# A hybrid encoder block on eight cores: accumulator banks by turns, the dense fill reordered, pads cleared by VectorE, and both value products of a unit ahead of its dense products

### What does this kernel compute?

```python
def mixer_layer(x, norm_g, w_in, w_pool, pool_scale, rpb, meta_bias, w_out):
    h = rms_norm(x, norm_g)
    proj = h @ w_in
    u, g_pool, q, k, v, g_na = jnp.split(proj, splits, axis=-1)      # 1024 columns each
    pool_out = pool_mixer(u, w_pool, pool_scale) * jax.nn.silu(g_pool)
    na_out = neighborhood_attention(q, k, v, rpb, meta_bias) * jax.nn.silu(g_na)   # 16 heads of 64
    return x + jnp.concatenate([pool_out, na_out], axis=-1) @ w_out

# neighborhood_attention: real tokens form a grid 64 wide; a query sees 8 rows x 16 columns and 16 meta tokens
        s_grid = jnp.einsum('bqhd,bkqjhd->bhqkj', q_r, k_r) * scale + bias
        s_meta = jnp.einsum('bqhd,bmhd->bhqm', q_r, km) * scale + mbias
        p = jax.nn.softmax(jnp.concatenate([s_meta, s_grid], axis=-1), axis=-1)
        return einsum(p_m, vm) + einsum(p_g, v_r)
```

### Which lines change?

In stage two, both value products of unit u-1 now stand directly behind the scores of unit u, ahead of both dense products. Banks 6 and 7 are taken by turns by value products, lone dense products and second dense products; a first dense product of two still goes to bank 0. VectorE's normalisation of the second head moves from behind the unit's last multiplication to behind part A's. The fill list gives each tile other products: pool products of a chunk come earlier, and two of the tile's own chunk end most tiles. The value loads of the next tile move from behind the tile's second unit to behind its fourth in the load queue. Clearing the unused cells of the weights when a four-query tile begins (`rezero`) moves from GpSimd to VectorE. In stage one, the key products of the last chunk have 288 columns instead of 384, and 32 columns of meta keys are copied and stored instead of 128.

```diff
-    fill = {0: zg(0, 0, 6) + qg(1) + zg(0, 6), 1: zg(1, 0, 4) + qg(2) + zg(1, 4, 6), 2: zg(1, 6) + zg(2, 0, 2) + qg(3) + zg(2, 2, 4),
-            3: zg(2, 4) + zg(NCH, 0, 2) + zg(3, 0, 4), 4: zg(3, 4, 6) + qg(4) + zg(3, 6)}
-    for t in range(5, 12):
-        fill[t] = zg(t - 1, 0, 4) + qg(t) + zg(t - 1, 4, 6)
-    fill[12] = zg(10, 6) + zg(11) + zg(9, 6)
+    fill = {0: zg(0, 0, 6) + qg(1) + zg(0, 6), 1: zg(1, 0, 6) + qg(2) + zg(1, 6), 2: zg(2, 0, 4) + qg(3) + zg(2, 4, 6),
+            3: zg(2, 6) + zg(NCH, 0, 2) + zg(3, 0, 6), 4: zg(3, 6) + qg(4), 5: zg(4, 0, 6) + qg(5) + zg(5, 0, 2)}
+    for t in range(6, 12):
+        fill[t] = zg(t - 1, 2, 6) + qg(t) + zg(t, 0, 2)
+    fill[12] = zg(10, 6) + zg(11, 2) + zg(9, 6)
     fill[13] = [f for c in (8, 7, 6, 5, 4) for f in zg(c, 6)]
-    return fill
+    share = {t: [len(fill[t]) * (fc + 1) // 8 - len(fill[t]) * fc // 8 for fc in range(KC)] for t in fill}
+    share[4] = [2, 2, 2, 1, 1, 1, 1, 0]
...
+    def acc_bank():
+        st['acc'] = 1 - st['acc']
+        return 6 + st['acc']
+
+    def weighted(u, par):
+        bk.take(('pv', u, par), (acc_bank(),))
...
-        if t in (4, 13) and fc < 2:
-            work.append(('rezero', u))
-            sg.mark('p_zeroed', ('rz', u))
-        n = len(fill[t])
-        mine = fill[t][n * fc // 8:n * (fc + 1) // 8]
+        mine = fill[u]
         scores(u)
         exponentials(u, 'B')
         if left:
             evict(left)
+        if t in (4, 13) and fc < 2:
+            work.append(('rezero', u))
+            sg.mark('p_pads_zeroed', ('rz', u))
         weights(u, 'B')
         if u > 0:
             weighted(u - 1, 0)
+            weighted(u - 1, 1)
             norm(u - 1, 0)
         exponentials(u, 'A')
         weights(u, 'A')
+        if u > 0:
+            norm(u - 1, 1)
         exponentials(u, 'C')
...
         elif mine:
-            product(mine[0], YBANK)
+            product(mine[0], acc_bank())
             evict(mine[0])
-        if u > 0:
-            weighted(u - 1, 1)
-            norm(u - 1, 1)
...
             left = mine[1]
-            product(left, YBANK)
+            product(left, acc_bank())
...
-        if fc == 1:
+        if fc == 3:
             v_need(t + 1)
...
-                    N = 512 if ci < NCH else 384
+                    N = 512 if ci < NCH else 288
...
+                elif w[0] == 'rezero':
+                    u = w[1]
+                    dve.wait_ge(*at['pv', u - 2, 1])
+                    cells = PT[u % 2][:, :, 0:EDGE].rearrange('p a (c x) -> p a c x', c=6)
+                    dve.eng.memset(cells[:, :, :, 64:96], 0.0)
+                    dve.eng.memset(cells[:, :, :, 192:256], 0.0)
+                    dve.eng.memset(PT[u % 2][:, :, EDGE + 64:EDGE + 128], 0.0).then_inc(at['rz', u][0], 1)
```

More of the change, by code:

```diff
@@ L321 @@
 SBANK = {'B': 0, 'A': 2, 'C': 4}
-XBANK, YBANK, PBANK = 0, 6, 7
+XBANK = 0
 EDGE = 6 * 256
@@ L384, in fill_of @@
     qg = lambda c: [('q', c, fc) for fc in range(KC)]
-    fill = {0: zg(0, 0, 6) + qg(1) + zg(0, 6), 1: zg(1, 0, 4) + qg(2) + zg(1, 4, 6), 2: zg(1, 6) + zg(2, 0, 2) + qg(3) + zg(2, 2, 4),
-            3: zg(2, 4) + zg(NCH, 0, 2) + zg(3, 0, 4), 4: zg(3, 4, 6) + qg(4) + zg(3, 6)}
-    for t in range(5, 12):
-        fill[t] = zg(t - 1, 0, 4) + qg(t) + zg(t - 1, 4, 6)
-    fill[12] = zg(10, 6) + zg(11) + zg(9, 6)
-    fill[13] = [f for c in (8, 7, 6, 5, 4) for f in zg(c, 6)]
-    return fill
+    fill = {0: zg(0, 0, 6) + qg(1) + zg(0, 6), 1: zg(1, 0, 6) + qg(2) + zg(1, 6), 2: zg(2, 0, 4) + qg(3) + zg(2, 4, 6),
[3 more added lines that the diff above has]
+    fill[12] = zg(10, 6) + zg(11, 2) + zg(9, 6)
+    fill[13] = [f for c in (8, 7, 6, 5, 4) for f in zg(c, 6)]
+    share = {t: [len(fill[t]) * (fc + 1) // 8 - len(fill[t]) * fc // 8 for fc in range(KC)] for t in fill}
+    share[4] = [2, 2, 2, 1, 1, 1, 1, 0]
+    out = []
+    for t in range(NTL):
+        for n in share[t]:
+            out.append([fill[t].pop(0) for _ in range(n)])
+        assert not fill[t]
+    return out
 def second_stage(sg, bk):
     work = []
-    st = dict(us=0, qb=0)
+    st = dict(us=0, acc=0)
     k_free = {}
@@ L479, in weights @@
         sg.mark('p_ready', ('p', u, part))
-    def weighted(u, par, bank=PBANK):
-        bk.take(('pv', u, par), (bank,))
+    def acc_bank():
[3 more added lines that the diff above has]
+        bk.take(('pv', u, par), (acc_bank(),))
         work.append(('pv', u, par))
@@ L531, in second_stage @@
     for fc in range(KC):
-        product(('q', 0, fc), YBANK + fc % 2)
+        product(('q', 0, fc), 6 + fc % 2)
         evict(('q', 0, fc))
     for G in range(2):
-        meta(0, G, YBANK + G)
+        meta(0, G, 6 + G)
     fill = fill_of()
@@ L594, in second_stage @@
     norm(len(UNITS) - 1, 0)
-    weighted(len(UNITS) - 1, 1, YBANK)
+    weighted(len(UNITS) - 1, 1)
     norm(len(UNITS) - 1, 1)
@@ L889, in evict_keys @@
                 copy(dst[:, 4:8], src(4))
-                copy(KMs[:, fc, :], ps[:, 256:384]).then_inc(at['ev', 'K', ci, fc][0], 1)
+                copy(KMs[:, fc, 0:32], ps[:, 256:288]).then_inc(at['ev', 'K', ci, fc][0], 1)
         def evict_values(q, copy, w):
@@ L1386, in gpsimd_program @@
                     pool.eng.memset(PT[1][:], 0.0).then_inc(at['pt0',][0], 1)
[L1387 to L1393, removed]
                 elif w[0] == 'convert':
@@ L1421, in gpsimd_first @@
                     if ci == NCH:
-                        pool.eng.dma_start(out=km_d, in_=KMs[:]).then_inc(at['km',][0], 16)
+                        pool.eng.dma_start(out=km_d[:, :, 0:32], in_=KMs[:, :, 0:32]).then_inc(at['km',][0], 16)
                 elif w[0] == 'vstore':
```

### Where does the old version spend its time?

How to read it: one execution, slowest core, us unless ns; L and a number is a source line. 1 busy time by engine, 2 the same in 40 slices (tenths; PEclk the granted TensorE clock), 3 DMA queues, 4 the chain that set the end, 5 groups by cost and what they waited for, 6 DMA issues and landing times.

```text
span 1730.1 us, 39490 instructions; the slowest of 8 cores (1708.7 to 1730.1 us)
## 1 busy us (share of the span) xinstructions
PE 1650.5 (95%) x14632; PEld 850.6 (49%) x14632; DVE 960.3 (56%) x1985; ACT 734.0 (42%) x1259; POOL 154.8 (9%) x262
## 2 busy tenths in 40 slices
PE   7999999999997989999999979999999999999998
PEld 3444554444454555555555544444444444444443
DVE  5344454442465655666666536655665566556654
ACT  4355543321464744656666732332333333332332
POOL 0021121112000000000122240000000000000000
PEclk9999999999998999999999989999999999999999
DMA  9799567564365567667444697552455244633421
GB/s 269 259 237 299 169 226 196 197 202 177 87 176 174 151 190 193 189 174 191 143 144 166 170 284 175 160 168 85 127 153 173 96 119 144 177 109 107 139 98 61
DMA packets 172035, 292.04 MB, mean 169 GB/s; under 512 B 72451, under 2 KB 102659, under 8 KB 163271
## 3 DMA queue, kind: packets, MB, share of 16 engines
q1 hardware_dynamic: 121367, 166.76, 32.8%
q0 software_dynamic: 37952, 95.68, 18.8%
q10 hardware_dynamic: 12528, 27.08, 4.9%
HBM read 197.70 MB, written 100.90 MB: 173 GB/s over the span
## 4 chain that ended last, share of the span: by engine, by line
PE 82%; DMA 8%; SPq 4%; ACT 2%; issue 2%; DVE 1%; POOL 0%; ACTq 0%; DVEq 0%; POOLq 0%
PE bankpair L1101 10%; PE bankquad L1101 10%; PE bankquad L1075 10%; PE bankpair L1075 9%; PE bankpair L983 9%; PE bankpair L1001 9%; PE bankquad L957 6%; PE bankquad L946 4%; PE bankpair L1058 4%; PE bankpair L946 3%; DMA sb_STG<-tf 3%; PE bankpair L957 2%; SPq L1549 2%; PE bankpair L1056 2%; PE bankpair L1034 1%
## 5 line engine op out<-in xcount | busy, mean ns | idle before, releaser
L1250 DVE TENSOR_TENSOR sb_PT<-sb_PT,sb_TF 128x768 bf16<-128x768 bf16 x320 | 155.4, 521 | 94.0 <-ACT sb_PT L1128 90.5
L1128 ACT ACTIVATE sb_PT<-bankquad 128x768 bf16<-128x768 f32 (+1 forms) x336 | 197.2, 668 | 8.7 <-ACT sb_Us L1136 8.6
L983 PE MATMUL bankpair<-sb_HT,sb_Wq 128*128 128x512 bf16 x768 | 185.0, 386 | 12.6 <-DMA sb_HT<-hT_s 8.3
L1001 PE MATMUL bankpair<-sb_Wz,sb_HT 128*128 128x512 bf16 x768 | 183.7, 383 | 10.9 <-ACT sb_Us L1136 7.9
L1075 PE MATMUL bankpair<-sb_HT,sb_Wg 128*128 128x512 bf16 x768 | 179.0, 381 | 5.8 <-DMA sb_HT<-hT_s 5.8
L1075 PE MATMUL bankquad<-sb_HT,sb_Wg 128*128 128x512 bf16 x768 | 175.6, 379 | 0.0
L1101 PE MATMUL bankpair<-sb_Wo,sb_MIX 128*128 128x512 bf16 x768 | 169.7, 379 | 0.0
L1101 PE MATMUL bankquad<-sb_Wo,sb_MIX 128*128 128x512 bf16 x768 | 167.7, 379 | 0.0
L1207 ACT ACTIVATE sb_junk<-sb_Y 128x1024 bf16<-128x1024 f32 x48 | 50.7, 1057 | 263.6 <-DVE sb_Y L1365 263.6
L1128 ACT ACTIVATE sb_PT<-bankpair 128x768 bf16<-128x768 f32 (+1 forms) x112 | 80.7, 721 | 188.4 <-PE bankpair L1034 182.0
L1056 PE MATMUL bankpair<-sb_VMb,sb_PM 128*128 128x65 bf16 x768 | 124.4, 195 | 23.1 <-DVE sb_ATT L1265 19.3
(11 more groups left out here) (136 smaller groups left out, 2111.8 us busy)
## 6 DMA issues: line engine op xcount, KB each, us to landing
sb_V<-v_s SPq DMA_DIRECT2D x224, 130.0 KB
sb_X<-xall SPq DMA_DIRECT2D x51, 512.0 KB, 6.4
sb_XR<-xall SPq DMA_DIRECT2D x48, 512.0 KB, 4.0
y<-sb_O POOLq DMA_DIRECT2D x48, 512.0 KB, 2.9
sb_HT<-hT_s SPq DMA_DIRECT2D x23, 1024.0 KB, 6.1
sb_KR<-kT_s SPq DMA_DIRECT2D x14, 1024.0 KB, 8.5
sb_UW<-u_s SPq DMA_DIRECT2D x54, 256.0 KB, 8.2
kT_s<-sb_KTs POOLq DMA_DIRECT2D x13, 1024.0 KB, 5.0
```

Of the source, the lines that this page charges most:

```text
L983: mm = pe.eng.matmul(banks[b][:, :], Wq[:, kc, fc * 128:(fc + 1) * 128], HT2[c % 2][:, kc, :], start=(kc == 0), stop=(kc == KC - 1))
L1001: mm = pe.eng.matmul(banks[b][:, :], src[:, kc, p0:p0 + 128], Wz[:, kc, cg * 512:(cg + 1) * 512], start=(kc == 0), stop=(kc == KC - 1))
L1128: act.eng.activation(out=weights_of(u, part), in_=src, func=AF.Exp, scale=0.125).then_inc(at['exp', u, part][0], 1)
L1250: dve.eng.tensor_tensor(out=p, in0=p, in1=e, op=ALU.mult).then_inc(at['p', u, part][0], 1)
```

### How fast was the old version?

| what | before |
|---|---|
| time, median of 3 runs (lowest to highest) | 1733.08 us (1731.13 to 1737.3) |
| the profiled execution | 1731.68 us |
| its span on the slowest core, core 3 | 1730.1 us |
| spans of the 8 cores | 1708.7 to 1730.1 us |
| granted TensorE clock, mean of a core | 0.988 to 0.994 |
| busy: TensorE, VectorE, ScalarE, GpSimd | 95%, 56%, 42%, 9% |
| chain that ended last: TensorE, DMA | 82%, 8% |

### What happened to the run time?

Change in run time: +0.52%.

The changed kernel took 1743.65 us (median of 8 runs, 1738.55 to 1907.0) beside 1733.72 us of the kernel before: a ratio of 1.0052, 95% interval 1.0038 to 1.0066, so 0.5% or about 9 us slower. Executions in which the cores of one die ran at a lower clock are left out of every ratio. The profiled execution took 1738.55 us.

A forecast was written before the change was run, and what follows sets the result against it. TensorE was taken to set the time, its chain being its own for 82%. New waits and removed ones came out even; 8 (fill order) + 3 (clock) + 2.5 (key columns) - 3 (query evictions), about 11 us, gave 1722 us, range 1709 to 1737.

The forecast's parts named there:

- case for slower: Stage two: query evictions ending 0.5 us late in some 36 query units, with lone products at 0.9 us: about 1742 us; chance 0.10.
- late query evictions: Stage two: with the second normalisation earlier, a query eviction ends about when the next scores start; 3 us set against the gains.
- together about 32 us: Stage two: TensorE's new waits from alternate banks, for normalisations and pool evictions, with four-query tiles shorter.
- 31 taken away: TensorE waits removed: 19.3 us for normalisations, 8.4 us for pool product evictions, 3.3 us for GpSimd's clearing.
- 0.7 us for each of 36 lone products: Single units: the second value product waits some 0.7 us, as the lone dense product's bank waits for the first normalisation.
- 0.45 us for each of 33 value products: After units whose second dense product is a pool product: the second value product waits 0.45 us for ScalarE's eviction.
- the fill order the gain: Query product that waited 8.3 us: its rows' load asked for about 4 us sooner, value loads behind it; 8 us gained.
- the clock: Matmuls behind the hidden-rows wait: the first eight took 3.57 us where eight take 1.89; an estimated 3 us gained.
- The key products: Stage one: 96 columns less in 64 matmuls, from 384 columns at 326 ns each; 2.5 us gained.

### Why was the prediction wrong?

The prediction was 1722 us, 11 us faster, and the kernel became 9 us slower. Most of its gains came where it put them; its costs were under-counted at two places. Its case for slower, 1742 us, was near the measured time in part by luck: it joined dearer lone products, which came, with late query evictions, which did not.

**The main cause: a lone dense product behind both value products.** In units with one dense product, that product now takes the bank of the first value product and so waits for its normalisation. Where lone pool products follow each other, this closes a loop: pool product, its eviction and the next exponential on ScalarE, multiplication and normalisation on VectorE, next pool product. No dense product runs beneath it, and a lone pool unit took 4.7 to 5.3 us in tiles 3 and 12. With only those products moved back between the two value products, the kernel went from 1.0052 to 0.9977 of the kernel before, more than the whole loss, and stage two from 618.2 to 608.1 us; tile 3, with the same ten products, fell from 41.5 to 34.9 us and tile 12 from 40.6 to 34.5. The Trainium skill, page "PSUM — Partial Sum Buffer", section "Engine vs sequencer instructions", says that ScalarE's and VectorE's queues are strictly first in, first out. The trace agrees: in tile 3 the exponential starts at 597.99 us, about as the eviction ahead of it ends (597.50 us and 0.58), though its scores ended at 597.70, and the normalisation (599.66 us) follows the multiplication ahead of it (598.91 us and 0.56).

**The step that failed: the new waits "together about 32 us", against 31 taken away, so "even".** I set 0.7 us for each of 36 lone products and 0.45 us for each of 33 value products behind a pool eviction. The 0.7 us was read from a unit with two dense products, where no loop closes: a lone query product between units with two waited just that (0.70 us in each of tiles 2 and 6 to 11, core 3), but lone pool products, which follow each other in tiles 3, 12 and 13, 1.2 us each (14.0 in 12 waits). I also took off for four-query tiles, which were not cheaper: in tile 13 lone pool products waited up to 1.4 us. So 37 us of new waits (14.0 for lone pool products, 7.1 for lone query products, 13.7 for evictions, 1.9 in tile 5) stood against the 31 taken away. That the sum came this near is luck, as only 23 lone products waited (12 and 11) and not 36. The lengths of the tiles show the loss whole. Where a tile's number of dense products changed, I take 3.5 us for two, an estimate (16 matmuls at 0.22 us). Then stage two's 10.2 us are, as means of the cores: tile 2 -9.3, tile 5 +7.0, tiles 3, 4 and 12 +9.4 (3.7 + 2.5 + 3.2), tile 13 -1.1 although the clearing's 3.3 are gone, tiles 0, 7 and 8 +4.0, which was not followed up, and the others +0.2.

**A wait that the sum did not have: tile 5.** Its second unit took 13.0 us, where the other units of that tile with two pool products take 5.4: 7.6 us. The new fill asks for 1 MB of hidden rows just ahead of tile 5's value loads, in the queue that also issues the stores of attention rows. The value product waited 3.9 us for its loads, then the normalisation 4.5 us for those stores. With that one load moved behind, at equal work, the unit took 5.4 us. The kernel then took 1.0018 of before instead of 1.0052, but the two intervals touch (up to 1.0039 and from 1.0038) and stage two was no shorter in the trace, so that the gain in time is not shown. I had counted the order of these loads as a help only. With the old fill list the unit still took 8.3 us, with 3.6 us of it waiting for the stores. So a part of the stretch has another source; that the value loads, which stand ahead of those stores, come two units later than before is a possible one, and no run tests it alone.

**The hidden rows: right in tile 2, not for the kernel.** I called the fill order the gain, 8 us and 3 for the clock. The wait of 8.3 us in tile 2 went, and the tile fell from 52.6 to 43.1 us. With the old fill list and everything else as changed, 8.45 us of it came back. The reason I gave beside it, that value loads stand behind the load, is not needed: they stood late in that run too. But tile 5 took most of it back, and with the old fill list, that wait included, the kernel took 1.0010 of before (0.9993 to 1.0028), not more than the changed kernel's 1.0052.

**The clock: right in place, then spent elsewhere.** In the stretch from 500 to 600 us the granted clock of core 3 was 0.95 before and 1.00 after; from 600 to 700 us it was 0.98 before and 0.95 after. The slow matmuls moved to tile 5: eight behind its wait took 3.57 us instead of 1.89.

**The key products: right in size.** The shortened ones took 286 ns, where those of 384 columns had taken 326: 64 x 40 ns is 2.6 us. Stage one was 2.1 us shorter in the profiled executions, but differs by more than that from core to core.

**Late query evictions, 3 us: wrong.** I expected a query eviction to hold up the next scores. Units with two query products took 5.39 us, 0.13 us less than before, and scores waited 0.2 us in all for such an eviction on core 3.

**What was kept back by the next stage.** Taking the loop out shortened tiles 3, 12 and 13 by 17.6 us (6.6 + 6.1 + 4.9), but the last unit of tile 13 grew from 8.1 to 16.5 us: stage three's first product waited for its hidden rows, 6.9 us on core 3 instead of 1.2. So about half of what those tiles gave was kept back at the end of stage two. Whether an earlier load would free it is not shown; no run tried that.

### What carries over to other kernels?

A product that hides a latency belongs between the two things that wait on each other. Grouping the value products was even here where two dense products followed and the first had a bank of its own (tile 9, 42.8 and 42.9 us), and closed a loop where one lone product took a bank just filled (tile 3, 37.8 and 41.5 us). So cost the sparse units by themselves and not from a full one. When a list of work also decides when loads are asked for, read the queue around each moved load: what was a wait in one tile can become the load in front of another tile's.

### What was not expected of the hardware?

On core 3, issuing the sixteen value loads of tile 5 from one queue took 21.5 us behind a 1 MB load and 17.1 us with that load moved behind them; a single one of the sixteen took 4.4 us to issue in the first case and at most 1.7 in the second. The stores of attention rows stood behind them in the queue and began 4.6 us later.
